# Twenty-two projection tiles by Strassen's seven products, with the own-row weight blocks gathered in the last stage

## The edit

Tiles 2 to 23 are now computed as 11 pairs of tiles. In a pair, the weights are a 2 by 2 matrix of blocks (two tiles, two halves of the 1024 channels), and u is a 2 by 2 matrix of blocks (two halves of the channels, two halves of the rows). Strassen's form in seven products gives the four half banks: each product M is 4 blocks of channels by three matmuls of 512 columns, so 84 matmuls a pair in place of 96. VectorE makes four sums of weight blocks for each pair in place (`sum`), and combines the seven products in seven steps of 128x512 (`c11`, `s6`, `u4`, `c12`, `u3`, `c22`, `c21`), with one bank copied out by ScalarE (`snap`). Sums of u for four of the seven operands are made once after u is ready, by VectorE and GpSimd, and split into high and low parts by all three engines. u with its sums takes 112 KB of a partition in place of 64 KB.

The split of the weights is done by slots of 128x512. Low parts are GpSimd's, but for SG, SB and GT, where every second slot is VectorE's. SG, SB and GT, with the loads of `w_mod_gate`, stand behind the last pair of tiles; before, they lay between the tiles. The dt product (64 columns) is taken inside the streamed part. Each engine has a list of its own for its order. The diff, cut to its core:

```diff
-RAW, RING = 3, 5
-TAIL_RAW = 8
+PIECES = 11
+TAIL_PIECES = 4
+RAWS = 3
+TAIL_RAWS = 8
+PAIRS = 12
+PRODUCTS = {1: ((0, 0), 0), 2: ((0, 1), 4), 3: ((0, 1), 1), 4: ((1, 1), 6), 5: ((1, 0), 3), 6: ((0, 0), 5), 7: ((1, 0), 2)}
+SUMS_FOR = {1: 0, 2: 0, 3: 3, 4: 0, 5: 1, 6: 2, 7: 4}
+SUMS_BY_POOL = (3, 6)
+def product_bank(p, m):
+    return {1: (0, 1), 2: (0, 0), 3: (0, 1), 4: (1, 0), 5: (1, 1), 6: (1, 0) if p == 1 else (0, 1), 7: (1, 0)}[m]
+PE_ORDER = order("""
+first:0 SCC:0 dtT:0 SCX:0 C:0 M:1.1 M:1.2 T:0 M:1.3 M:1.6 SCC:1 M:1.5 decay:0 SCX:1 M:1.7 Z:0.0 T:1 M:1.4 Z:0.1 C:1
...
+M:8.3 T:15 M:8.7 SCX:5 M:8.4 yT:4 SCC:6 M:9.1 T:16 WA:8 M:9.2 A:5 WA:9 M:9.6 C:6 M:9.5 T:17 M:9.3 state:5 M:9.7 Z:3.0
...
+M:11.2 A:6 Z:3.3 M:11.6 state:6 M:11.5 y:6 M:11.3 T:21 M:11.7 SCC:7 M:11.4 yT:6 SCX:7 SG:0 T:22 WA:12 SB:0 T:23 WA:13
+A:7 SG:1 state:7 qT:0 SB:1 y:7 GT:0 qT:1 yT:7 GT:2 WB:0 GT:1 gate:0 WB:1 GT:3 WB:2 WA:14 WB:3 mT:0 WA:15 WO:0 mT:1 WO:2
+WO:1 WO:3
+""")
+DVE_ORDER = order("""
+sum:1.1 UL:0.2 UL:1.2 conv:0.1 dt:0 conv:0.2 sum:1.2 conv:0.3 sum:1.3 conv:1.1 dt:1 conv:1.2 SCX:0 conv:1.3 dt:2 dt:3
...
+s6:9 C:6 u4:9 T:17 c12:9 conv:18.1 state:5 conv:18.2 u3:9 conv:18.3 sum:10.1 c22:9 sum:10.2 c21:9 y:5 sum:10.3
...
+POOL_ORDER = order("""
+US:2.3 US:3.3 UL:2.3 US:0.6 US:1.6 US:2.6 lo:4 lo:5 UL:3.3 UL:0.5 UL:1.5 US:3.6 UL:2.5 UL:3.5 lo:6 lo:7 lo:8 UL:0.6
+UL:1.6 UL:2.6 UL:3.6 lo:9 lo:10 lo:11 lo:12 lo:13 lo:14 lo:15 lo:16 am:0 lo:17 lo:18 lo:19 lo:20 lo:21 lo:22 lo:23 am:1
...
+    u7 = [place(f"u7_{k}", [P, N_OPERANDS, 2, HALF], F32R) for k in range(4)]
+    w_parts = place("w_parts", [P, PIECES, HALF], F32R)
+    raw_pair = place("raw_pair", [P, 2, 2, HALF])
...
             def split_lo(n):
-                pool.wait_ge(hi_done, split_count(n))
-                for j in range(2):
-                    for h in range(LO_PARTS):
-                        cs = slice(LO_COLS * h, LO_COLS * (h + 1))
-                        last = g_.tensor_tensor(lo_unit(n)[:, j, cs], raw_unit(n)[:, j, cs], hi_unit(n)[:, j, cs],
-                                                ALU.subtract)
+                pool.wait_ge(hi_done, n + 1)
+                for h in range(LO_PARTS):
+                    cs = slice(LO_COLS * h, LO_COLS * (h + 1))
+                    last = g_.tensor_tensor(part_of(n, 1)[:, cs], raw_block(n)[:, cs], part_of(n, 0)[:, cs], ALU.subtract)
                 last.then_inc(lo_pool, 1)
...
+            def add_weights(p, step):
+                dst, first, second, op = {1: ((1, 0), (1, 0), (1, 1), ALU.add), 2: ((0, 0), (1, 0), (0, 0), ALU.subtract),
+                                          3: ((0, 1), (0, 1), (0, 0), ALU.subtract),
+                                          4: ((1, 0), (1, 1), (0, 0), ALU.subtract)}[step]
...
+                v.tensor_tensor(raw_pair[:, dst[0], dst[1], :], raw_pair[:, first[0], first[1], :],
+                                raw_pair[:, second[0], second[1], :], op).then_inc(sum_s, 1)
...
+                elif kind == "u4":
+                    wait_used(dve, ("M", (i, 5)))
+                    dve.wait_ge(str_s, steps(i, 2))
+                    v.tensor_tensor(snap[:, 0, :], pair[1][:, HALF:SEQ], snap[:, 1, :], ALU.add).then_inc(str_s, 1)
+                elif kind == "c12":
+                    wait_used(dve, ("M", (i, 3)))
+                    dve.wait_ge(str_s, steps(i, 3))
+                    v.tensor_tensor(pair[0][:, HALF:SEQ], pair[0][:, HALF:SEQ], snap[:, 0, :], ALU.add).then_inc(str_s, 1)
...
+                if kind == "M":
+                    p, m = i
+                    op, (of, half) = PRODUCTS[m][1], product_bank(p, m)
                     wait_lo(pe, n)
-                    pe.wait_ge(conv_s, 3 * (i - 1))
-                    tile_part(n, i, 0, range(KT))
-                elif kind == "Q":
-                    tile_part(unit[("P", i)], i, 1, range(KT)).then_inc(used, 1)
+                    if m == 1:
+                        pe.wait_ge(conv_s, 3 * (2 * p - 1))
+                    elif m == (3 if p == 1 else 6):
+                        pe.wait_ge(snap_s, p)
+                    elif m == (7 if p == 1 else 3):
+                        pe.wait_ge(str_s, steps(p, 2))
+                    elif m == (6 if p == 1 else 5):
+                        pe.wait_ge(conv_s, 3 * 2 * p)
+                    elif m == 4:
+                        pe.wait_ge(str_s, steps(p, 5))
...
+                    for k in range(4):
+                        f = slice(P * k, P * (k + 1))
+                        last = three(pair[of][:, HALF * half:HALF * (half + 1)], part_of(n, 0)[:, f], part_of(n, 1)[:, f],
+                                     u7[k][:, op, 0, :], u7[k][:, op, 1, :], k == 0, k == 3)
+                    last.then_inc(used, 1)
```

More of the change, by code:

```diff
@@ L122, in numbered @@
-def numbered():
[L124 to L134, removed]
+N_SLOTS = {"first": 4, "M": 1, "Z": 2, "WA": 2, "SG": 8, "SB": 8, "GT": 8}
@@ new lines, with o_bank_of @@
+O_BANKS |= {job: 1 for job in [("SCC", 2), ("SCX", 2), ("C", 2), ("SCC", 4), ("C", 4), ("SCX", 5), ("C", 6), ("SCC", 7)]
+            + [("WA", i) for i in (1, 5, 9)]}
+def o_bank_of(job):
+    kind, i = job
+    if job in O_BANKS:
+        return O_BANKS[job]
+    if kind == "Z":
+        return 1
+    return 0 if kind in WINDOWS + ("WA",) else None
+def numbered():
+    slot, rawn, tfill, ofill = {}, {}, {}, {}
+    n = r = t = 0
+    fills = [1, 1, 0, 0, 0, 0]
+    for job in PE_ORDER:
+        kind, i = job
+        slot[job], rawn[job], tfill[job] = n, r, t
+        n += N_SLOTS.get(kind, 0)
+        r += N_RAWS.get(kind, 0)
+        t += N_TFILLS.get(kind, 0)
+        bank = o_bank_of(job)
+        if bank is not None:
+            again = kind in WHOLE and i % 2 or kind == "Z" and i[1]
+            ofill[job] = fills[bank] - 1 if again else fills[bank]
+            fills[bank] += 0 if again else 1
+    return slot, rawn, tfill, ofill, n, r
@@ L137, in tile_kind, with ring @@
+def ring(n_all, n_tail, size, extra, extra_first):
+    own = [(n_tail + k) % size for k in range(size)]
+    more = [size + k for k in range(extra)]
+    tail = more + own if extra_first else own + more
+    place = [n % size if n < n_tail else tail[(n - n_tail) % len(tail)] for n in range(n_all)]
+    before = [max([m for m in range(n) if place[m] == place[n]], default=None) for n in range(n_all)]
+    return place, before
 def tile_kind(i):
@@ L145, in conv_tile, with build, raw_loads @@
     return 16 + g if r == 0 else 2 * g + r - 1
[L148 to L153, removed]
-    def lo_by_vector(n):
[L157 to L165, removed]
+def build(nc, x, par_in, rows_in, w_mod, w_mod_gate, w_dt, w_tiles, w_units, out):
+    jobs = PE_ORDER
+    slot, rawn, tfill, ofill, n_slots, n_raws = numbered()
+    pos = {job: k for k, job in enumerate(jobs)}
+    slots = [(job, k) for job in jobs for k in range(N_SLOTS.get(job[0], 0))]
+    raws = [(job, k) for job in jobs for k in range(N_RAWS.get(job[0], 0))]
+    tail, raw_tail_0 = slot[("SG", 0)], rawn[("SG", 0)]
+    pieces = [(n, lo) for n, (job, _) in enumerate(slots) for lo in range(2 if job[0] in ("first", "M") else 1)]
+    piece = {of: k for k, of in enumerate(pieces)}
+    piece_place, piece_before = ring(len(pieces), piece[(tail, 0)], PIECES, TAIL_PIECES, False)
+    slot_before = [max([pieces[piece_before[piece[(n, lo)]]][0] for lo in range(2)
+                        if (n, lo) in piece and piece_before[piece[(n, lo)]] is not None], default=-1)
+                   for n in range(n_slots)]
+    raw_place, raw_before = ring(n_raws, raw_tail_0, RAWS, TAIL_RAWS, True)
+    LAST = PAIRS - 1
+    def lo_by_vector(n):
+        (kind, _), k = slots[n]
+        return kind in BLOCKS and k % 2 == 1
     def lo_value(n):
-        return sum(lo_by_vector(m) == lo_by_vector(n) and m not in whole_units for m in range(n + 1))
+        return sum(lo_by_vector(m) == lo_by_vector(n) for m in range(n + 1))
+    def raw_loads(r):
+        return sum(raw_place[m] == raw_place[r] for m in range(r + 1))
     top = [1152]
@@ L275, in build @@
     ows = nc.alloc_psum_tensor("ows", [P, SEQ], F32)
-    ow = [ows[:, HALF * k:HALF * (k + 1)] for k in range(2)]
+    o_banks = [of[:, HALF * k:HALF * (k + 1)] for of in (ows, *pair) for k in range(2)]
     last_columns = tb[tfill[("mT", 0)] % 2][:, 0:QUARTER]
@@ L330, in raw_loads @@
[L330 to L342, removed]
-    def lo_unit(n):
-        return w_lo[:, n % RING, :].rearrange("p (j c) -> p j c", j=2)
@@ L347, in last_unit, with raw_unit, raw_block @@
-    def last_unit(job):
-        return unit[job] + N_UNITS[job[0]] - 1
+    WIN_ORDER = [job for job in jobs if job[0] in WINDOWS]
+    C_ORDER = [i for kind, i in jobs if kind == "C"]
+    SCX_ORDER = [i for kind, i in jobs if kind == "SCX"]
+    assert C_ORDER == SCX_ORDER == list(range(KT))
+    def raw_unit(r):
+        k = raw_place[r]
+        return raw_own[:, k, :] if k < RAWS else raw_more[k - RAWS][:]
+    def raw_block(n):
+        (kind, i), part = slots[n]
```

(157 more changed lines are left out.)

1054 lines of the change are left out of this document (565 added, 489 removed), and 10 rows, old and new, of tables (jobs, own).

## The program it belongs to

```python
D_MODEL = SEQ = 1024; SSM_D_INNER = 2048; SSM_HEADS = 32; SSM_GROUPS = 8; SSM_STATE = 128

u = layer_norm(x) * (1 + scale) + shift          # shift, scale, gate = split(c @ w_mod + b_mod)
proj = u @ w_in
z, xbc, dt_raw, sc_b, sc_c, sc_x, sc_g = split(proj)
xs, bm, cm = split(silu(causal_depthwise_conv(xbc, conv_ssm_w, conv_ssm_b)))   # 4 taps
dt = softplus(dt_raw + dt_bias)
y = ssd_chunked_scan(xs * dt, dt * -exp(a_log), bm, cm) + d_skip * xs
y = rms_by_group(y * silu(z)) * ssm_norm_w
y_a = y @ w_branch_a
y_b = (silu(sc_g) * sc_b * causal_depthwise_conv(sc_c * sc_x, conv_sc_w)) @ w_branch_b
g_a, g_b = split(sigmoid(u @ w_gate + b_gate))
out = layer_norm(2 ** 0.25 * x + gate * ((g_a * y_a + g_b * y_b) @ w_out), ln_g, ln_b)
```

## Where the time went without the edit

| what | value |
|---|---|
| time, median of 3 runs | 543.44 us (543.0 to 544.94) |
| profiled execution, span of the slowest core | 542.6 us (cores 539.7 to 542.6) |
| PE busy | 513.3 us (95%) |
| DVE busy | 261.1 us (48%) |
| ACT busy | 231.6 us (43%) |
| POOL busy | 298.0 us (55%) |
| HBM read | 86.81 MB, 161 GB/s over the span |
| granted TensorE clock, mean | 0.998 |

### Its profile

How to read it: one execution, slowest core, us unless ns; L and a number is a source line. 1 busy time by engine, 2 the same in 40 slices (tenths; PEclk the granted TensorE clock), 3 DMA queues, 4 the chain that set the end, 5 groups by cost and what they waited for, 6 DMA issues and landing times.

```text
span 542.6 us, 6992 instructions; the slowest of 8 cores (539.7 to 542.6 us)
## 1 busy us (share of the span) xinstructions
PE 513.3 (95%) x2568; PEld 423.1 (78%) x2568; DVE 261.1 (48%) x403; ACT 231.6 (43%) x309; POOL 298.0 (55%) x427
## 2 busy tenths in 40 slices
PE   2289999999999999999999999999999999999994
PEld 0168689888888888888888888888888888888553
DVE  2889767143426055516424641464244427136635
ACT  0577676534165325434271427142723365245220
POOL 1455554865195757684691479136912585496400
PEclk9999999999999999999999999999999999999999
DMA  8999245555057532953762167234241444338981
GB/s 229 330 331 277 100 113 156 156 194 161 34 163 225 156 120 81 274 188 97 228 197 77 43 228 181 75 108 146 95 156 40 149 111 148 98 116 228 336 289 39
DMA packets 26341, 87.79 MB, mean 162 GB/s; under 512 B 2882, under 2 KB 3138, under 8 KB 26308
## 3 DMA queue, kind: packets, MB, share of 16 engines
q1 hardware_dynamic: 26308, 87.35, 51.7%
HBM read 86.81 MB, written 0.52 MB: 161 GB/s over the span
## 4 chain that ended last, share of the span: by engine, by line
PE 92%; DMA 4%; SPq 1%; DVE 1%; ACT 0%; issue 0%; DVEq 0%; ACTq 0%
PE pair L1089 15%; PE pair L1091 15%; PE pair L1090 15%; PE ows L1239 8%; PE ows L1089 5%; PE ows L1091 5%; PE ows L1090 5%; PE tbs L1294 4%; DMA w_sc<-w_mod 4%; PE tbs L1229 4%; PE ows L1114 3%; PE pair L1150 3%; PE pair L1157 1%; PE ows L1256 1%; PE tbs L1302 1%; PE tbs L1140 1%
## 5 line engine op out<-in xcount | busy, mean ns | idle before, releaser
L677 POOL TENSOR_TENSOR w_lo<-raw,w_hi 128x256 fp32r<-128x256 f32 x344 | 250.8, 767 | 181.8 <-ACT w_hi L504 181.7
L1089 PE MATMUL pair<-u,w_hi 128*128 128x512 f32 x352 | 139.8, 397 | 0.0
L1091 PE MATMUL pair<-u,w_lo 128*128 128x512 f32 x352 | 137.3, 390 | 0.0
L1090 PE MATMUL pair<-u,w_hi 128*128 128x512 f32 x352 | 137.2, 390 | 0.0
L884 DVE SCALAR_TENSOR_TENSOR cv<-pair,par,cv 128x1023 f32<-128x1023 f32 (+2 forms) x72 | 92.0, 1279 | 25.7 <-ACT cv L566 24.0
L504 ACT CAST w_hi<-raw 128x1024 fp32r<-128x1024 f32 x87 | 88.3, 1044 | 30.8 <-DMA raw<-w_units 30.4
L1091 PEld LDWEIGHTS pair<-u,w_lo 128*128 128x128 f32 x352 | 66.1, 188 | 14.0
L1089 PEld LDWEIGHTS pair<-u,w_hi 128*128 128x128 f32 x352 | 66.1, 188 | 13.4 <-issue 0.2
L1090 PEld LDWEIGHTS pair<-u,w_hi 128*128 128x128 f32 x352 | 66.2, 188 | 13.2 <-issue 0.2
L911 DVE TENSOR_TENSOR xw<-tbs,wdec 128x512 f32<-128x512 f32 x32 | 20.6, 686 | 92.0 <-PE tbs L1229 92.0
L576 ACT ACTIVATE cv<-cv 128x1024 f32<-128x1024 f32 x23 | 24.3, 1060 | 81.9 <-DVE cv L884 81.8
(11 more groups left out here) (195 smaller groups left out, 619.2 us busy)
## 6 DMA issues: line engine op xcount, KB each, us to landing
raw<-w_units SPq DMA_DIRECT2D x92, 512.0 KB, 4.3
w_win<-w_windows SPq DMA_DIRECT2D x24, 512.0 KB, 6.1
w_sc<-w_mod SPq DMA_DIRECT2D x16, 512.0 KB, 20.8
raw_tail<-w_units SPq DMA_DIRECT2D x12, 512.0 KB, 10.5
xt<-x SPq DMA_DIRECT2D x8, 512.0 KB, 11.3
wm<-w_mod_gate SPq DMA_DIRECT2D x8, 512.0 KB, 4.6
bg_row<-rows SPq DMA_DIRECT2D x3, 256.0 KB, 6.1
x_own<-x SPq DMA_DIRECT2D x1, 512.0 KB, 9.9
```

The costliest lines, as they stand in the source:

```text
L677: last = g_.tensor_tensor(lo_unit(n)[:, j, cs], raw_unit(n)[:, j, cs], hi_unit(n)[:, j, cs], ALU.subtract)
L1089: mm(bank, s_hi, m_hi, start=start, stop=False)
L1090: mm(bank, s_hi, m_lo, start=False, stop=False)
L1091: return mm(bank, s_lo, m_hi, start=False, stop=stop)
```

## A guess before measuring

The prediction took TensorE to bound the kernel: 30.8 us fewer matmuls would give 512.7 us, plus 3 us for misses, 7 us at the start and 4 us in the last stage, 526.7 us; it predicted 526 us, range 516 to 540.

## Timing with the edit

New time over old: 1.018, so slower.

The changed kernel takes 554.73 us (median of 4 runs), against 543.97 us for the kernel before on the same chip. One of the four, 602.27 us, was a slow run with the cores of one die at a lower clock, and the ratio of 1.018, with a 95% interval of 1.014 to 1.022, goes by the other three (552.69, 552.79 and 556.68 us). By that ratio the change makes the kernel slower by 1.8%. The profiled execution took 556.68 us, and its slowest core spans 555.0 us; the eight cores span 541.2 to 555.0 us, where before they lay within 3 us of one another.

The account below looks back on a forecast made before the run.

Parts of the forecast that it names:

- 132 matmuls at 0.233 us, all on the path, 30.8 us less: TensorE, 11 pairs of tiles: 12 of 96 matmuls go from each, all on the path, saving 30.8 us.
- 3 us for misses between the products: Middle, between pairs: VectorE's combines and taps are just hidden under two products; 3 us added for misses.
- The 6.5 us between two products: From product 3 of a pair to product 1 of the next: VectorE's combines and four taps take 6.5 us.
- 7 us at the start: After the streamed tiles: GpSimd's sums and low parts, and tile 0's taps, delay the first products; 7 us added.
- could do in 28 us: Start: some 33 us of GpSimd work stands in front of products that TensorE could do in about 28 us.
- 4 us in the last stage: Last stage: loads wanted at 375 GB/s against 327 moved, GpSimd just even, eleven loads ahead soften it; 4 us added.
- 512.7: Whole kernel: forecast time in us after taking off 30.8 us of matmuls, before any added costs.
- The way to the other side: VectorE late in each of 11 pairs (28 us), start and end doubled (22 us): 562.7 us; slower by over 0.5%: chance 0.06.

## Review

### Why the prediction was wrong

It was forecast that the change would make the kernel faster, 526 us with a range of 516 to 540 us and a chance of 0.90. The kernel took 554.7 us against 544.0 us.

**The main cause.** The change takes work off TensorE, and more than that is lost at the two ends. At the start, making and splitting the sums of u and reading c from SBUF keep VectorE and GpSimd full from 70 to 100 us (29.5 and 27.8 of 30 us busy), and the tile products behind the streamed part begin at 92.95 us where they had begun at 67.58 us. Without the sums of u the changed kernel took 540.6 us, 14 us less. With c read from PSUM it took 10.6 us less than the same kernel with c in SBUF (both without the small dt product in the streamed part, whose removal alone brought nothing: 556.9 us). In the last stage, the loads of `w_mod_gate` and their products on VectorE, now behind the last pair of tiles, cost 9.3 us: without them the kernel took 544.6 us. With all three out it took 518.9 us.

**"132 matmuls at 0.233 us, all on the path, 30.8 us less": right in kind, but 23.4 us came.** The 132 matmuls are gone and TensorE stayed the bound of the middle. But the tile matmuls that remain take 0.237 us each from start to start, where they took 0.2295 us, on every core at the full clock. At these rates the 22 tiles went from 1056 x 0.2295 = 242.4 us to 924 x 0.237 = 219.0 us, and what makes the matmuls longer was not tried. With the sums of u, the dt product, `w_mod_gate` and c in SBUF all gone, 164 matmuls less lowered TensorE's busy time by 30.8 us, not by 38.

**"3 us for misses between the products": enough.** From 100 to 400 us TensorE was busy 298.9 of 300 us. The price of the additions behind it was too low: 0.69 us was taken for all of VectorE's new operations from a row that reads PSUM. The combines, which read PSUM, took 0.69 us, but the weight sums, with both operands in SBUF, took 1.00 us in the mean while GpSimd worked, and up to 1.8 us at the start. The 6.5 us between two products also add up to 6.4.

**"7 us at the start", for sums and low parts of u ahead of the first products: this is the step that failed.** The start lost 21 us: 18.9 us until the first product and 2 us at the lower clock. Three things were missed.
- The sum counted GpSimd's work after the streamed part only. The sums of u are not all made after u is ready: two of GpSimd's sums and two of its low parts of u stand inside the streamed part, with three sums of VectorE. The low part of the dt weights, which stood behind all of the masks before, now stands ahead of the second block's. Each block's mask (a product that blanks rows), on which ScalarE's cast and TensorE's next matmuls wait, is in the same queue. And VectorE was not idle half the time there, as the forecast had it of the other engines: from 54 to 70 us it had been busy for 11.6 of 16 us before the change already.
- It took each engine's durations as if the other were not there. Before, VectorE's second operand was c in PSUM, and a mask of GpSimd took 0.22 us. With c in SBUF the same mask had a median of 1.03 us, and VectorE's reductions had means of 1.64 and 1.45 us in place of 1.27 and 1.28 us. That ScalarE now copies c to SBUF was not read as a cost.
- It said TensorE "could do in 28 us" what GpSimd prepares in 33 us, a difference of 5 us. But nothing of those 28 us could begin until tile 0 had its taps, and in VectorE's queue nine operations (sums, low parts) stand between the last low part of u itself and the first of these: it started at 85.9 us though its tile was ready at 79.2 us. Moving the taps ahead of the sums did not help (558.1 us), as the product then waited for GpSimd's low parts instead, so both queues were too long.

The second of these can be seen in GpSimd's timeline: the same four operations (low parts of weights) ahead of the first mask, before and then after.

```profile
24.97 3.22 POOL L677 TENSOR_TENSOR w_lo<-raw,w_hi 128x256 fp32r<-128x256 f32 x4
```

```profile
24.75 6.15 POOL L926 TENSOR_TENSOR w_parts<-raw_pair,w_parts 128x256 fp32r<-128x256 f32 x4
```

The Trainium skill, in "SBUF — State Buffer" under "Who interferes with whom", states that a VectorE instruction with two SBUF inputs contends with a GpSimd instruction that reads SBUF, while one with at most one SBUF input, outside its two-port modes, does not. The traces agree: GpSimd's mask took 0.22 us with c in PSUM, a median of 1.03 us and at most 1.25 us with c in SBUF, which is about one VectorE reduction (1.27 us).

**"4 us in the last stage": undersized.** On the slowest core it was 13.5 us: from 400 us to the end TensorE idled 17.1 us in place of 7.0, and another 3.4 us went where it was granted the lower clock level (1.2 GHz) behind such pauses. That the stage wants more than the full queues moved (375 GB/s against 327) was seen. But the 4.2 MB of `w_mod_gate` were not in the sum, 13 us at 327 GB/s, and neither was the order of VectorE's list, in which a product with them stands ahead of a combine that TensorE waits for (6.9 us of VectorE standing still on the slowest core). The metric is the slowest core, and the cores of the profiled runs span 541.2 to 555.0 us with the loads and 536.5 to 541.4 us without; in two other runs with them they were 7 us apart. Whether the transfers, VectorE's products or their place in its list cost more was not tried.

The terms as measured, put into the same sum, give 512.7 + 7.4 + 1.1 + 21 + 13.5 = 555.7 us, beside the 554.7 us of the kernel.

**The way to the other side** that was named, with 562.7 us, had two parts: VectorE answers late at every pair, and start and end cost twice what they were given. The first did not happen (1.1 us of idle time from 100 to 400 us). The second did, and more: three times as much at either end.

What stays open: why the tile matmuls take 0.237 us in place of 0.2295 us, and how the cost of the last stage is split. The blocks SG, SB and GT were not put back between the tiles in any run, so what gathering them costs beyond the loads of `w_mod_gate` was not tried.

### What to carry to other kernels

When a trick takes work from the bound engine, add up the preparation it needs in the stretch where nothing else can hide it, engine by engine and in the order of each queue, with the first product that waits for it as the deadline. Treat VectorE and GpSimd as one resource where a VectorE operation has two operands in SBUF, and leave an operand in PSUM if it can stay there. Check after the change that the matmuls that remain still take what they took. Loads that used to lie between long stretches of matmuls may not be free at the end: count the bytes of the last stage against what the queues can move, and put no operation that waits for a load ahead of one that the bound engine waits for.

### What the runs showed of the hardware

- A GpSimd operation of 16 columns can take nearly as long as the VectorE operation it meets: 0.22 us beside reductions that read one operand from PSUM, 1.03 us in the median and up to 1.25 us beside reductions with both operands in SBUF, which take 1.27 us undisturbed.
- VectorE's addition of 128x512 took 0.69 us with one operand in PSUM and 1.00 us in the mean with both in SBUF (0.68 us at the least, 1.75 us beside GpSimd's sums at the start).
- After 8.3 us without a matmul TensorE was granted the lower clock level (1.2 GHz): starts 0.43 us apart in place of 0.23, for some 5 us. After a pause of 0.7 us it kept the upper level. The length of a pause alone does not tell: eight matmuls took 3.6 us at the lower level after 1.8 us without one (from 69.9 us in the changed kernel), and 2.3 us at the upper level after 2.4 us without one (from 59.4 us in the run with c in PSUM).
- The same matmul of 128x512 took 0.2295 us from start to start on all eight cores before and 0.237 us on all eight after, at a granted clock of 1.00 in both.
